# One taken-out semaphore per engine for the dense stages, and the gate weights split a stage earlier

**Profiler page.** One profiled execution on the slowest core, in us unless ns is written; L12 is line 12 of the kernel. 1 busy time (PEld: TensorE's weight loads), 2 busy tenths in 40 slices (PEclk: granted clock), 3 DMA queues, 4 the chain that ended last, 5 costly groups with the idle time before them and its releaser, 6 DMA issues.

```text
span 3498.1 us, 60585 instructions
## 1 busy us (share of the span) xinstructions
PE 3234.1 (92%) x22714; PEld 2954.2 (84%) x22714; DVE 1491.4 (43%) x2413; ACT 1132.1 (32%) x1707; POOL 396.6 (11%) x515
## 2 busy tenths in 40 slices
PE   5999998699999999999888777799889999999998
PEld 4878876699999999999876455599889999999997
DVE  2333332554543333233254444454454444444444
ACT  3333332322334233233143223233343343333432
POOL 2444442000000000000000122200000000000000
PEclk8999999799999999999766788899999999999999
DMA  6766663577787766554310678655434444444442
GB/s 204 228 200 192 207 207 112 163 235 253 251 272 242 237 192 219 172 161 148 114 31 23 209 257 285 222 166 166 143 97 147 151 158 144 144 144 149 154 129 80
DMA packets 432455, 612.68 MB, mean 175 GB/s; under 512 B 13863, under 2 KB 361704, under 8 KB 431200
## 3 DMA queue, kind: packets, MB, share of 16 engines
q1 hardware_dynamic: 380258, 411.90, 36.9%
q0 software_dynamic: 52112, 199.66, 17.3%
HBM read 598.01 MB, written 30.01 MB: 180 GB/s over the span
## 4 chain that ended last, share of the span: by engine, by line
PE 88%; DMA 3%; DVE 3%; SPq 2%; issue 1%; ACT 1%; DVEq 0%; ACTq 0%; POOL 0%; PEldq 0%; POOLq 0%
PE bank L1234 20%; PE bank L1236 20%; PE bank L1235 20%; PE bank L1168 3%; PE bank L1166 3%; PE bank L1167 3%; PE bank L1121 3%; DMA sb_krow<-in_cache_nsa_kv 2%; PE bank L1196 2%; PE bank L1343 1%; PE bank L1367 1%; PE bank L1424 1%; PE bank L1142 1%; PE bank L1270 1%; PE bank L1408 1%
## 5 line engine op out<-in xcount | busy, mean ns | idle before, releaser
L1619 DVE TENSOR_TENSOR sb_w_lo<-sb_raw,sb_w_hi 128x1024 fp32r<-128x1024 f32 x592 | 724.5, 1225 | 861.9 <-ACT sb_w_hi L818 855.5
L1234 PE MATMUL bank<-sb_act_hi,sb_w_hi 128*128 128x320 f32 x3200 | 999.8, 312 | 71.0 <-DVE sb_act_lo L1646 59.9
L1236 PE MATMUL bank<-sb_act_lo,sb_w_hi 128*128 128x320 f32 x3200 | 993.6, 311 | 0.0
L1235 PE MATMUL bank<-sb_act_hi,sb_w_lo 128*128 128x320 f32 x3200 | 993.6, 310 | 0.0
L818 ACT ACTIVATE sb_w_hi<-sb_raw 128x1024 fp32r<-128x1024 f32 x592 | 624.5, 1056 | 872.9 <-PE bank L1236 824.2
L1234 PEld LDWEIGHTS bank<-sb_act_hi,sb_w_hi 128*128 128x128 f32 x3200 | 605.6, 189 | 84.4 <-issue 76.5
L1235 PEld LDWEIGHTS bank<-sb_act_hi,sb_w_lo 128*128 128x128 f32 x3200 | 605.4, 189 | 0.0
L1236 PEld LDWEIGHTS bank<-sb_act_lo,sb_w_hi 128*128 128x128 f32 x3200 | 605.0, 189 | 0.0
L1234 PE MATMUL bank<-sb_hid_hi,sb_w_hi 128*128 128x320 f32 x1024 | 321.2, 314 | 3.5 <-ACT sb_rl L1022 3.5
L1567 DVE TENSOR_TENSOR sb_keyT_lo<-bank,sb_keyT_hi 128x512 fp32r<-128x512 f32 x256 | 177.2, 692 | 331.1 <-ACT sb_keyT_hi L767 310.3
L1235 PE MATMUL bank<-sb_hid_hi,sb_w_lo 128*128 128x320 f32 x1024 | 317.2, 310 | 0.0
(11 more groups left out here) (351 smaller groups left out, 3462.0 us busy)
## 6 DMA issues: line engine op xcount, KB each, us to landing
sb_raw<-in_w_mlp SPq DMA_DIRECT2D x64, 2048.0 KB, 8.6
sb_raw<-in_w_in SPq DMA_DIRECT2D x60, 2048.0 KB, 8.2
sb_ada_half<-in_w_ada POOLq DMA_DIRECT2D x64, 1024.0 KB, 7.9
sb_ada_raw<-in_w_ada SPq DMA_DIRECT2D x16, 2048.0 KB
sb_krow<-in_cache_nsa_kv SPq DMA_DIRECT2D x128, 256.0 KB, 4.8
sb_vrow<-in_cache_nsa_kv POOLq DMA_DIRECT2D x128, 256.0 KB, 6.0
sb_raw<-in_w_conv_proj SPq DMA_DIRECT2D x8, 2048.0 KB, 8.1
sb_raw<-in_w_attn_proj SPq DMA_DIRECT2D x8, 2048.0 KB, 8.1
```

Source lines behind the costliest of these rows:

```text
L1234: mm(out, w_hi[:, buf, k, :], x_hi[:, kk, :], start=(kk == 0), stop=False)
L1235: mm(out, w_lo[:, buf, k, :], x_hi[:, kk, :], start=False, stop=False)
L1236: last = mm(out, w_hi[:, buf, k, :], x_lo[:, kk, :], start=False, stop=(kk == KT - 1))
L1619: V.tensor_tensor(w_lo[:, buf], raw[:, (t // 2) % 2, CH * ch:CH * ch + CH, P * (t % 2):P * (t % 2) + P], w_hi[:, buf].bitcast(F32), ALU.su ...
```

**Timings so far.**

| | before |
|---|---|
| time, median of 3 | 3494.1 us (3493.02 to 3496.59) |
| the profiled execution's own time | 3499.68 us |
| its span | 3498.1 us, 60585 instructions |
| its mean granted TensorE clock | 0.938 |
| PE busy | 3234.1 us (92%) |
| PEld busy | 2954.2 us (84%) |
| DVE busy | 1491.4 us (43%) |
| ACT busy | 1132.1 us (32%) |
| chain that ended last | PE 88%; DMA 3%; DVE 3%; issue 1%; ACT 1% |
| its largest lines | PE L1234, L1235, L1236: 20% each |

**Reference program.**

```python
h = rmsnorm(x, lw['norm1_g']) * (1 + sc1) + sh1
parts = jnp.split(h @ lw['w_in'], list(np.cumsum(W_IN_SPLITS)[:-1]), axis=-1)
q, k_cmp, v_cmp, k_slc, v_slc, k_win, v_win, g_nsa, u_in, b_gate, c_gate, m_attn, m_conv = parts
o_cmp, o_slc, o_win, kv_rows, win_state = nsa_fn(q, kv, cw)
g = jax.nn.sigmoid(g_nsa).reshape(B, S, 3, N_KV_HEADS, GROUP, 1)
o_attn = (g[:, :, 0] * o_cmp + g[:, :, 1] * o_slc + g[:, :, 2] * o_win).reshape(B, S, N_HEADS * HEAD_DIM)
conv_y, conv_state = short_conv(c_gate * u_in, conv_prev, lw['conv_w'], lw['conv_b'])
z = b_gate * conv_y
mixed = (jax.nn.sigmoid(m_attn) * (o_attn @ lw['w_attn_proj'])
         + jax.nn.sigmoid(m_conv) * (z @ lw['w_conv_proj']))
x = x + g1 * (mixed @ lw['w_out'])
h2 = rmsnorm(x, lw['norm2_g']) * (1 + sc2) + sh2
x = x + g2 * (jnp.square(jax.nn.relu(h2 @ lw['w_mlp1'])) @ lw['w_mlp2'])
```

**Patch.**

`s_ev` becomes two semaphores, `s_ev_a` for tiles that ScalarE takes out and `s_ev_d` for those of VectorE, each with its own count of tiles at the start of a stage. `dense_pe` gets the semaphore and first count of its own stage (`own`) and of the stage before (`prev`). Its first iteration stands outside the loop: there each of the first four tiles waits for the last tile that its own bank held in the stage before. The waits for a whole stage between the calls go. The load and the split of the gate weights stand ahead of MA, not behind it, and the two gate transposes on TensorE follow the first tile of Q, not the gate product. Activations, products and take-outs are the same.

```diff
+EA_MC, EA_MA, EA_Q, EA_KV, EA_MLP = 0, 16, 32, 48, 72
+ED_CONV, ED_WC, ED_WA, ED_WO, ED_MLP = 0, 48, 64, 80, 96
...
# SyncE
-            dense(T_MA, 16, lambda c: w_in[:, :, ds(c + COL_MA, 256)])
             sp.wait_ge(s_zl, KT)
             sp.dma_start(gw[:, :, :], w_in[:, :, COL_G:COL_G + P]).then_inc(s_gld, 16)
+            dense(T_MA, 16, lambda c: w_in[:, :, ds(c + COL_MA, 256)])
             dense(T_Q, 16, lambda c: w_in[:, :, ds(c + COL_Q, 256)])
...
# ScalarE
             dense_act(T_WC, 16, ada_row_only(ADA_FIRST + 20))
+            act.wait_ge(s_gld, 16)
+            act.wait_ge(s_ev_d, ED_WA + CREDIT)
+            act.activation(gw_hi[:, :, :], gw[:, :, :], ACT.Copy).then_inc(s_gate, 1)
             dense_act(T_MA, 16, ev_to(ga, T_MA, ACT.Sigmoid, ADA_FIRST + 24))
 
-            act.wait_ge(s_gld, 16)
-            act.wait_ge(s_ev, T_MA + CREDIT)
-            act.activation(gw_hi[:, :, :], gw[:, :, :], ACT.Copy).then_inc(s_gate, 1)
             act.wait_ge(s_gate, 3)
             act.activation(gT[:, :], bank[7][0:48, 0:NT], ACT.Sigmoid).then_inc(s_gate, 1)
             act.wait_ge(s_gate, 6)
...
# TensorE
-            def dense_pe(t0, n, x_hi, x_lo, per=4, outer=None, groups=None, sem_groups=s_h, after=lambda i, j: None):
+            def dense_pe(t0, n, x_hi, x_lo, own, prev=None, per=4, outer=None, groups=None, sem_groups=s_h, after=lambda i, j: None):
 
                 times = n // per
-                with pe.Fori(0, times) as i:
+                taken, first = own
+
+                def tiles(i):
                     for j in range(per):
                         t = t0 + j
                         step = i * per if outer is None else outer * 32 + i * 4
-                        pe.wait_ge(s_ev, step + t + 1 - 4 + CREDIT)
+                        if not isinstance(i, int) or i * per + j >= 4:
+                            pe.wait_ge(taken, first + i * per + j - 3 + CREDIT)
+                        elif prev is not None:
+                            pe.wait_ge(prev[0], prev[1] + j - 3 + CREDIT)
                         for ch in range(2):
                             pe.wait_ge(s_lo, step * 2 + 2 * t + ch + 1 + CREDIT)
-                            if j == 0 and groups:
+                            if isinstance(i, int) and j == 0 and groups:
                                 pe.wait_ge(sem_groups, groups[ch])
...
+                tiles(0)
+                with pe.Fori(1, times) as i:
+                    tiles(i)
...
-            pe.wait_ge(s_ev, T_MC + CREDIT)
-            dense_pe(T_MC, 16, act_hi, act_lo, after=ada_tile(16))
-            pe.wait_ge(s_ev, T_WC + CREDIT)
+            dense_pe(T_MC, 16, act_hi, act_lo, (s_ev_a, EA_MC), (s_ev_d, ED_WC), after=ada_tile(16))
             pe.wait_ge(s_zl, 16)
-            dense_pe(T_WC, 16, z_hi, z_lo, after=ada_tile(20))
-            pe.wait_ge(s_ev, T_MA + CREDIT)
-            dense_pe(T_MA, 16, act_hi, act_lo, after=ada_tile(24))
+            dense_pe(T_WC, 16, z_hi, z_lo, (s_ev_d, ED_WC), (s_ev_a, EA_MA), after=ada_tile(20))
+            dense_pe(T_MA, 16, act_hi, act_lo, (s_ev_a, EA_MA), (s_ev_d, ED_WA), after=ada_tile(24))
...
-            pe.wait_ge(s_gate, 5)
-            for qt in range(2):
-                last = tr(bank[6][:, 64 * qt:64 * qt + 48], gT[:, P * qt:P * qt + P], ident[0:48, 0:48])
-            last.then_inc(s_gate, 1)
-            dense_pe(T_Q, 16, act_hi, act_lo, after=ada_tile(28))
-            dense_pe(T_KV, 24, act_hi, act_lo)
+            def gates_turn(i, j):
+
+                if isinstance(i, int) and j == 0:
+                    pe.wait_ge(s_gate, 5)
+                    for qt in range(2):
+                        last = tr(bank[6][:, 64 * qt:64 * qt + 48], gT[:, P * qt:P * qt + P], ident[0:48, 0:48])
+                    last.then_inc(s_gate, 1)
+                ada_tile(28)(i, j)
+
+            dense_pe(T_Q, 16, act_hi, act_lo, (s_ev_a, EA_Q), (s_ev_a, EA_Q), after=gates_turn)
+            dense_pe(T_KV, 24, act_hi, act_lo, (s_ev_a, EA_KV), (s_ev_a, EA_KV))
...
-            pe.wait_ge(s_ev, T_WO + CREDIT)
-            dense_pe(T_WO, 16, mx_hi, mx_lo, groups=(16, 24), after=square_sums(0))
+            dense_pe(T_WO, 16, mx_hi, mx_lo, (s_ev_d, ED_WO), (s_ev_d, ED_WO), groups=(16, 24), after=square_sums(0))
...
             def mlp(f, last):
-                dense_pe(T_MLP, 16, act_hi, act_lo, outer=f, groups=(26, 28))
-                pe.wait_ge(s_ev, f * 32 + T_MLP + 16 + CREDIT)
-                pe.sem_inc(s_pass[1], 1)
+                dense_pe(T_MLP, 16, act_hi, act_lo, (s_ev_a, f * 16 + EA_MLP), (s_ev_d, f * 16 + ED_MLP), outer=f, groups=(26, 28))
                 after = square_sums(1) if last else lambda i, j: None
-                dense_pe(T_MLP + 16, 16, hid_hi, hid_lo, outer=f, after=after, sem_groups=s_hid,
+                dense_pe(T_MLP + 16, 16, hid_hi, hid_lo, (s_ev_d, f * 16 + ED_MLP), (s_ev_a, f * 16 + EA_MLP + 16), outer=f, after=after, sem_groups=s_hid,
                          groups=(f * 16 + 8 + CREDIT, f * 16 + 16 + CREDIT))
...
# VectorE
                 tile_done(i, T_WC + j)
+                dve.wait_ge(s_ev_a, i * 4 + EA_MC + j + 1 + CREDIT)
...
-            dve.wait_ge(s_ev, T_WC + CREDIT)
             dense_dve(T_WC, 16, ev_wc)
-            dense_dve(T_MA, 16, ada_only(24))
-
             dve.wait_ge(s_gate, 1)
             V.tensor_tensor(gw_lo[:, :, :], gw[:, :, :], gw_hi[:, :, :].bitcast(F32), ALU.subtract).then_inc(s_gate, 1)
+            dense_dve(T_MA, 16, ada_only(24))
+
             dve.wait_ge(s_gate, 4)
```

More of the change, by code:

```diff
@@ L349, in build_step @@
         s_chunk = sem("chunk_multiplied")
-        s_ev = sem("tile_taken_out")
+        s_ev_a = sem("tile_taken_out_act")
+        s_ev_d = sem("tile_taken_out_dve")
         s_z = sem("z_split_done")
@@ L521, in _ @@
             sp.dma_start(w1p[:, 1], A["w_cmp_v1"][0].rearrange("(r d) f -> d r f", d=P)).then_inc(s_w2, 16)
-            sp.wait_ge(s_ev, T_WA + CREDIT)
+            sp.wait_ge(s_ev_a, EA_MLP + CREDIT)
             sp.dma_start(w2p[:, 0, :], A["w_cmp_k2"][0]).then_inc(s_w2, 16)
@@ L648, in _ @@
                                    A["state_win_kv"][0, b, NSTEP:WIN].rearrange("t k h d -> t (k h d)")).then_inc(s_win, 16)
-            pool.wait_ge(s_ev, T_WA + CREDIT)
+            pool.wait_ge(s_ev_a, EA_MLP + CREDIT)
             m = Steps(pool, s_pool, chain.value())
@@ L856, in ev_conv @@
                     m = 2 * (j // 6) + j % 2
-                    act.wait_ge(s_ev, i * 12 + T_CONV + j + 1 + CREDIT)
+                    act.wait_ge(s_ev_d, i * 12 + ED_CONV + j + 1 + CREDIT)
                     fence()
@@ L868, in ev @@
                     fence()
-                    act.activation(dst[:, ds(i * 4 + j, 1), :], bank[j % 4][:, 0:NT].unsqueeze(1), func).then_inc(s_ev, 1)
+                    act.activation(dst[:, ds(i * 4 + j, 1), :], bank[j % 4][:, 0:NT].unsqueeze(1), func).then_inc(s_ev_a, 1)
                 return ev
@@ L1021, in ev_hidden @@
                     act.wait_ge(s_hid, f * 16 + i * 4 + j - 3 + CREDIT)
-                    act.activation(rl[:, j, :], bank[j][:, 0:NT], ACT.Relu).then_inc(s_ev, 1)
-                    act.wait_ge(s_ev, n + T_MLP + j + 1 + CREDIT)
+                    act.activation(rl[:, j, :], bank[j][:, 0:NT], ACT.Relu).then_inc(s_ev_a, 1)
+                    act.wait_ge(s_ev_a, f * 16 + i * 4 + EA_MLP + j + 1 + CREDIT)
                     fence()
@@ L1238, in dense_pe @@
                         after(i, j)
-            dense_pe(T_CONV, 48, act_hi, act_lo, per=12, groups=(2, 4), after=ada_conv)
-            pe.wait_ge(s_ev, T_MC + CREDIT)
-            dense_pe(T_MC, 16, act_hi, act_lo, after=ada_tile(16))
-            pe.wait_ge(s_ev, T_WC + CREDIT)
+                tiles(0)
+                with pe.Fori(1, times) as i:
+                    tiles(i)
+            dense_pe(T_CONV, 48, act_hi, act_lo, (s_ev_d, ED_CONV), per=12, groups=(2, 4), after=ada_conv)
+            dense_pe(T_MC, 16, act_hi, act_lo, (s_ev_a, EA_MC), (s_ev_d, ED_WC), after=ada_tile(16))
             pe.wait_ge(s_zl, 16)
-            dense_pe(T_WC, 16, z_hi, z_lo, after=ada_tile(20))
-            pe.wait_ge(s_ev, T_MA + CREDIT)
-            dense_pe(T_MA, 16, act_hi, act_lo, after=ada_tile(24))
+            dense_pe(T_WC, 16, z_hi, z_lo, (s_ev_d, ED_WC), (s_ev_a, EA_MA), after=ada_tile(20))
+            dense_pe(T_MA, 16, act_hi, act_lo, (s_ev_a, EA_MA), (s_ev_d, ED_WA), after=ada_tile(24))
             pe.wait_ge(s_gate, 2)
@@ L1255, in _ @@
             last.then_inc(s_gate, 1)
-            pe.wait_ge(s_gate, 5)
-            for qt in range(2):
-                last = tr(bank[6][:, 64 * qt:64 * qt + 48], gT[:, P * qt:P * qt + P], ident[0:48, 0:48])
-            last.then_inc(s_gate, 1)
-            dense_pe(T_Q, 16, act_hi, act_lo, after=ada_tile(28))
-            dense_pe(T_KV, 24, act_hi, act_lo)
-            pe.wait_ge(s_ev, T_WA + CREDIT)
+            def gates_turn(i, j):
[7 more added lines that the diff above has]
```

(28 more changed lines are left out.)

**Outcome.** Run time went down by 1.1%.

The changed kernel takes 3437.05 us in the median of 22 runs (3424.82 to 3443.57). The kernel before, run beside it, takes 3466.41 us (3445.71 to 3496.59, 22 runs). The ratio is 0.9893 with a 95% interval of 0.9869 to 0.9918, so the change saves 1.07%, about 37 us in the mean.

The account below looks back on a forecast made before the run. TensorE was taken to bound the dense stages; 14.8 us of its idle stretches plus 2.7 us of low clock made 17.5 us, and a little less than one more, giving 3477 us, range 3468 to 3488 us.

Parts of the forecast that it names:

- the level from which the saving was taken: Starting time of the whole kernel, 3494.1 us, from which 17.5 us were taken to forecast 3477 us.
- CONV to WC, waits on the last tiles taken out: Dense stages from CONV to WC: TensorE's idle waits there go, 3.4 us saved.
- WC to gate product, last WC tile and gate split: From WC to the gate product: TensorE's waits, mostly for rounding and subtraction of gate weights, go, 6.7 us saved.
- gate matmuls at the high clock: Gate product: some 21 matmuls run every 0.15 us instead of 0.27, 2.7 us saved.
- gate transposes' wait: Gate transposes on TensorE: they no longer wait for the sigmoid, a little less than one us saved.
- WO and MLP, waits from first to second half: WO and MLP: waits from first to second half go, 3.5 us in three places, about 4.7 in four.
- the gate split hides at the start of MA: Start of MA: two added operations go unseen by TensorE, weights being two tiles ahead and tiles lasting over 7 us.
- the second half of the MLP would not wait: MLP, first tile's second chunk: the first chunk's 3.6 us should cover rounding and subtraction, though not by much.
- The way to the other side: Sixteen peeled first iterations: fresh code stalls TensorE 1.6 us each, 26 us against 18, ending at 3502 us; slower: chance 0.04.

**Why the prediction was wrong in its number, and what held.**

**The main cause.** The change saved about 37 us (ratio 0.9893, 0.9869 to 0.9918) in two parts. Some 23 us are idle stretches of TensorE between dense stages, with the low clock behind them: between profiled executions with the same form of attention, 19.3 to 21.0 us less are spent in the dense stages. The other 14 us come from the prompt attention, which the change doesn't touch. With the same instructions it takes either 233 us, at a mean granted clock of 0.59 (the long form), or 197 to 199, at 0.73 or 0.74 (the short one); the kernel before took the long form in 54 of its 109 runs, the changed one in none of 28. Moving the gate split alone did that (none of 12), but the gate stall is not what makes the long form: with the stall in place and 1.2 us of useless matmuls added, it was gone (11 of 12 runs at 3470.78 us or below, one at 3483.14), and in the changed kernel, without a gate stall, 2.4 us of them brought it back (nine of 12 runs at 3469 to 3477 us, attention 233.8 us). What all of these kernels change is the time at which the attention is reached, and that is the cause as far as the runs go; the added matmuls also move the code behind them, and a delay that moves no code was not run.

**The step that failed: the level from which the saving was taken.** The forecast, 3477 us with a range down to 3468, is 3494.1 us less 17.5. The three runs behind 3494.1 were all of the upper group; over 22 runs the kernel before has a median of 3466.41 us and a mean of 3459.6 in its lower group. The sum put the change of the attention at nothing, as no line of it changed. Of the 40 us between 3477 and the measured 3437, 34.5 are this (3494.1 - 3459.6), and 5.6 are that the change saved 23.1 us inside the lower group and not 17.5. The profile of before showed the attention at a granted clock of 0.6 to 0.7 in slices in which TensorE was busy eight tenths, and that was not asked about. The time lay there: in the profiles the short form takes 34.5 to 36.3 us less than the long one.

**The terms of the dense stages held.** Forecast were 17.5 us and a little less than one more; measured, between the profile of before with the short attention and the two of the changed kernel, 19.3 and 21.0.

| | forecast | measured, first profile | second |
|---|---|---|---|
| CONV to WC, waits on the last tiles taken out | 3.4 | 4.3 | 5.5 |
| WC to gate product, last WC tile and gate split | 6.7 | 7.2 | 7.2 |
| gate matmuls at the high clock | 2.7 | 2.6 | 2.6 |
| gate transposes' wait | under 1 | 1.4 | 1.3 |
| WO and MLP, waits from first to second half | 4.7 | 3.8 | 4.4 |

The first came out larger since the clock falls behind the 2.5 us of waiting too: in the records of the granted clock, both profiles of before have a low stretch of 3.4 us there, at half the clock, and the changed kernel has none from 649 us to just ahead of the prompt compression. The second profile is the fairer partner for this row: at the start of CONV it has a low stretch of 3.4 us, as the profile of before that it is compared with has, and the first has one of 6.8. The last row came out smaller: the waits of about 1.2 us each were three in the rows and reckoned as four.

**Two parts by themselves.** With the semaphores and peeled iterations alone both groups of runs came down by 13 to 14 us, and eight of 12 runs were still long, so that the ratio was 0.9989 (0.9944 to 1.0035). With the gate part alone 10.1 us went from the dense stages and all long runs with them, ratio 0.9934 (0.9897 to 0.9971).

**That the gate split hides at the start of MA was right.** ScalarE's 1.90 us and VectorE's 2.29 us lie between two weight splits there, and TensorE waits for neither in MA.

**That the second half of the MLP would not wait was right.** No wait on the hidden tiles is left; the first chunk covers rounding and subtraction.

**The way to the other side didn't come.** The rival was that sixteen stretches of fresh code would stall TensorE by 1.6 us each, a price that no row gave. With only the first iterations peeled the kernel ran at 0.9964 (0.9919 to 1.0009) of before, and no dense stage grew by more than 0.4 us.

**What stays open.** Why a certain time of arrival leads to the long form was not found. In all traces the level of the clock changes on an even grid of time, which lies anew in each execution. The clock goes low on this grid while TensorE waits ahead of the prompt compression, and how long before the compression that is tells where in the grid the kernel arrives. In the four profiled executions with the gate stall and no added work it is 3.40 to 3.88 us, so the arrival seems to be held near one place of the grid. It was argued, and not shown, that low stretches that end on the grid do this. Over all 11 profiles, the two with the long attention have 2.92 and 3.40 us, and the nine with the short one 1.42 to 2.15 or 3.48 to 3.88. So the place alone might decide, but two long ones are few, and 3.40 (long) and 3.48 (short) lie close: it isn't shown. As 2.4 us of added work bring the long form back in most runs, it is by luck of its length, not by design, that the changed kernel is free of it.

**What to carry to other kernels.**

Where several engines take tiles out by turns, give each its own count and let each bank wait for its own last tile; a wait for a whole stage costs its length at every change of stage, and may cost the clock for some us behind it. Put the preparation of an odd small product into a stage in which the preparing engines have time.
Before a time is taken as the level to reckon from, look at the granted clock of every stage, also of those that the change leaves alone: a stage in which TensorE is busy at the low level may have a second form. Here 1.2 us of added work took 15 us off the mean of the kernel before, and 2.4 us put 28 us onto that of the changed one, where the work of the change itself was worth 23. Take many runs and look at them one by one; a median over two groups tells of their shares, not of the kernel.

**What the runs showed of the hardware.**

The same 850 TensorE instructions of the prompt attention ran in 233.3 us or in 197 to 199 us, by whether the granted clock was at 1.2 GHz for 37.5 us of a head or came to 2.4 GHz inside its value products (448 ns against 341 ns for one of their matmuls). Over the 11 profiles, with all the variants of the kernel, the long form took 233.3 and 233.8 us and the short one 194.0 to 204.7. In the long form TensorE was busy 35.25 of the 37.5 us at the low level and the clock didn't rise; it rose for the 10.3 us after that, of which TensorE was busy 6.09, and so on through the four heads. In the dense stages of the changed kernel the clock stayed at 2.4 GHz from 649 us to the end of KV.
The form went with shifts of 1.2 and 2.4 us made about 176 us ahead of the prompt compression: 54 of 109 long runs without a shift, one run between the groups and none long of 12 with the first, eight of 12 with the second; in the changed kernel none of 28, none of six and nine of 12. The Trainium skill, page "TensorE: Matmul & The Clock Gate", section "Part 1: The HAM clock gate", says that what watches TensorE's activity runs freely and doesn't start anew with a kernel. By that, the same kernel may meet it differently in each run, and the traces agree: two profiled executions of the kernel before took 233.3 and 197.0 us for the attention. The same section says that for modelling the warm-up of the clock costs less than one per cent of a typical kernel's span. Here the two groups of runs lie 34.2 us apart, 0.98% of 3494 us, and that is no warm-up but a pattern that comes again with each head.
